# A mixture-of-experts kernel: the order of chunks 4 and 5 in the up products

## What was changed

In the second half of the up products, chunks 4 and 5 now go chunk by chunk over all groups, like chunks 0 to 3. Their slot is given back after the last group of chunk 5. Then chunks 6 and 7 go group by group, as before; the transposes of group 0 still stand before the third group, or after the second where there are two.

```diff
                 pe.wait_ge(t.s_ysb, i * NG + 1)
                 spread_bias(i)
+                for k in range(K_EACH, K_EACH + 2):
+                    if k == K_EACH:
+                        pe.wait_ge(t.s_w1[k // 2], i * 16 + 16)
+                    for g in range(groups):
+                        mm = up(k, g)
+                mm.then_inc(t.s_w1used, 1)
                 for g in range(groups):
                     if g == NG - 1:
                         pe.wait_ge(t.s_slots, i + 4)
                         turn_act(i, 0)
-                    for k in range(K_EACH, KB):
+                    for k in range(K_EACH + 2, KB):
                         if g == 0 and k % 2 == 0:
                             pe.wait_ge(t.s_w1[k // 2], i * 16 + 16)
                         mm = up(k, g)
```

## The computation

```python
h = xb @ w_mlp1[e] + b_mlp1[e]            # 1024 -> 2048: the up products
glu, lin = jnp.split(h, 2, axis=-1)
glu = jnp.minimum(glu, SWIGLU_LIMIT)
lin = jnp.clip(lin, -SWIGLU_LIMIT, SWIGLU_LIMIT)
a = glu * jax.nn.sigmoid(SWIGLU_ALPHA * glu) * (lin + 1)
return a @ w_mlp2[e] + b_mlp2[e]          # 1024 -> 1024: the down products
```

## Where the time went without the edit

| what | value |
|---|---|
| time, median of 3 runs | 1544.01 us (1543.83 to 1544.32) |
| the profiled execution's own time | 1544.37 us |
| its span in the trace | 1542.5 us |
| TensorE matmuls busy | 1405.6 us (91%) |
| VectorE, ScalarE, GpSimd busy | 713.4, 576.9, 332.2 us |
| up products, L1091 | 572.4 us busy, 46.2 us idle before them |
| down products, L1117 | 287.3 us busy, 4.4 us idle before them |
| weight transfers of the experts | 192 of 2048 KB, 19.0 us from issue to landing (median) |

### One profiled run, no edit

How to read it: one execution, slowest core, us unless ns; L and a number is a source line. 1 busy time by engine, 2 the same in 40 slices (tenths; PEclk the granted TensorE clock), 3 DMA queues, 4 the chain that set the end, 5 groups by cost and what they waited for, 6 DMA issues and landing times.

```text
span 1542.5 us, 34091 instructions
## 1 busy us (share of the span) xinstructions
PE 1405.6 (91%) x12913; PEld 745.6 (48%) x12914; DVE 713.4 (46%) x1751; ACT 576.9 (37%) x1096; POOL 332.2 (22%) x222
## 2 busy tenths in 40 slices
PE   6999899899995989999999999999889898999992
PEld 4888676666774334333443443334334333334331
DVE  7999977787215523322232332233223322323237
ACT  4544435655224224322242333333333333223333
POOL 2778786412651000000000000000000000000000
PEclk9999999999998999999999999999999999999996
DMA  4222221111339499999999999999999999999996
GB/s 171 96 95 82 95 82 69 41 42 42 130 131 387 147 363 426 429 428 401 373 409 423 429 429 423 428 427 428 427 428 415 427 415 426 428 392 404 428 420 269
DMA packets 51523, 474.49 MB, mean 308 GB/s; under 512 B 9120, under 2 KB 9504, under 8 KB 26912
## 3 DMA queue, kind: packets, MB, share of 16 engines
q1 hardware_dynamic: 41280, 453.09, 71.1%
q0 software_dynamic: 8480, 16.79, 2.9%
q10 hardware_dynamic: 1728, 4.14, 0.7%
HBM read 470.84 MB, written 16.78 MB: 316 GB/s over the span
## 4 chain that ended last, share of the span: by engine, by line
PE 46%; DMA 19%; issue 1%; DVE 1%; ACT 1%; DVEq 0%; SPq 0%; POOLq 0%; ACTq 0%
PE bank L1091 28%; DMA big<-in_d_w 17%; PE bank L1117 13%; PE bank L1075 1%; PE bank L1103 1%; PE bank L1084 1%; DMA y_rows<-mix,sidx 1%; PE bank L174 0%; PE bank L1067 0%; ACT mix L1049 0%; DMA xT<-y_rows 0%; DVE xT L1364 0%; DVE uT L1358 0%; ACT xT L1056 0%; PE bank L1097 0%
## 5 line engine op out<-in xcount | busy, mean ns | idle before, releaser
L1091 PE MATMUL bank<-big,ring 128*32 128x512 f32 x4992 | 572.4, 605 | 46.2 <-DMA big<-in_d_w 26.9
L1091 PEld LDWEIGHTS bank<-big,ring 128*32 128x32 f32 x4992 | 153.1, 111 | 387.8 <-issue 347.6
L1117 PE MATMUL bank<-big,mix 128*32 128x256 f32 x4992 | 287.3, 381 | 4.4 <-DMA big<-in_d_w 4.3
L1117 PEld LDWEIGHTS bank<-big,mix 128*32 128x32 f32 x4992 | 163.7, 110 | 98.8 <-DMA big<-in_d_w 7.8
L1049 ACT ACTIVATE mix<-bank,sgate 32x256 f32<-32x256 f32 x384 | 178.8, 466 | 66.4 <-PE bank L1117 42.7
L1037 ACT ACTIVATE ring<-ring 128x256 f32<-128x256 f32 x96 | 40.0, 416 | 320.9 <-DVE ring L1257 320.9
L984 POOL DMA_INDIRECT ring<-u_rows,gidx x34 | 34.4, 1011 | 578.5 <-PE bank L1084 565.7
L1034 ACT ACT_TABLE_LOAD x32 | 41.1, 1283 | 253.8 <-PE bank L1075 253.8
L499 PE MATMUL bank<-mix_r,sm_r 128*128 128x512 f32 x304 | 122.1, 402 | 7.4 <-POOL ring_r L238 7.4
L499 PE MATMUL bank<-mix_r,ring_r 128*128 128x512 f32 x320 | 124.9, 390 | 0.0
L499 PE MATMUL bank<-uT_r,sm_r 128*128 128x512 f32 x304 | 118.6, 390 | 0.0
(11 more groups left out here) (284 smaller groups left out, 1710.7 us busy)
## 6 DMA issues: line engine op xcount, KB each, us to landing
big<-in_d_w SPq DMA_DIRECT2D x192, 2048.0 KB, 19.0
ring<-in_d_dense SPq DMA_DIRECT2D x66, 512.0 KB, 3.2
big<-y_rows SPq DMA_DIRECT2D x2, 2048.0 KB, 20.5
xT<-in_d_xT SPq DMA_DIRECT2D x4, 512.0 KB, 5.9
uT<-in_d_x SPq DMA_DIRECT2D x1, 2048.0 KB, 9.6
u_rows<-xT ACTq DMA_DIRECT2D x4, 512.0 KB, 10.5
xT<-y_rows SPq DMA_DIRECT2D x1, 2048.0 KB, 13.8
xT<-y_rows SPq DMA_DIRECT2D x4, 512.0 KB, 5.5
```

The costliest lines, as they stand in the source:

```text
L1091: mm = pe.matmul(halves(bank[g][c * G:(c + 1) * G, :], FC), t.xe[:, k, PLACE[g]:PLACE[g] + G], cols, start=(k == 0), stop=(k == KB - 1), t ...
L1117: mm = pe.matmul(bank[PY[g % 2]][c * G:(c + 1) * G, 0:FC], t.aT[:, g, x, b * G:(b + 1) * G], t.w2[:, b, x, c * FC:(c + 1) * FC], start=(b ...
```

## Expected

Weight transfers were taken to bind most of the expert loop, TensorE in stretches between. A 2.4 us gain per such start, 0.8 us waits per expert and up to 1 us less dry time summed to +0.5 us: 1544.5 us, 1541 to 1549.

## Timing with the edit

About level: a run takes 0.23% more time than it did.

The changed kernel takes 1547.6 us (median of 10 runs, 1545.85 to 1551.13) against 1544.12 us before (10 runs, 1542.5 to 1544.89): a ratio of 1.0023, 95% interval 1.0015 to 1.0031. It is slower by 3.5 us. The profiled execution of after took 1551.13 us (span 1549.3), so it lies 3.5 us above its median; the one of before (span 1542.5) lies at its median.

A forecast was written before the change was run, and what follows sets the result against it.

The forecast's parts named there:

- near nothing: Whole kernel: all terms together give +0.5 us; the case "same" had a chance of 0.6.
- a case to which I had given a chance of 0.24: Slower: the new wait is 1.4 us rather than 0.8, both stretches pay in full: +7 us, 1551.
- the sum: Expert loop: +1.6 us in the first stretch, about 0 in the last, up to 1 us of dry time gone elsewhere.
- The size of the wait: Transposes of group 0: 1.8 us of TensorE's work against VectorE's 2.24 us, about 0.8 us wait in every expert.
- the gain where TensorE waits for chunks 6 and 7: At each such start only 5.36 us of products remain, not 5.36 + 3.57: about 2.4 us gained, net of the new wait.
- The freed slot: Slot of chunks 4 and 5 comes free 3.5 us earlier; worth nothing alone, as a down-weight slot ends the dry spell.
- two stretches without waits for weights: First, five further experts until the last dry release: -2.4 + 5 x 0.8 = +1.6 us; last, three further: about 0.

## Afterwards

### Why the prediction came out as it did

The main cause of the slowdown is a wait that the change made: TensorE needs the activations of group 0 for its transposes 1.8 us of products after that group ends instead of 3.6, and VectorE and ScalarE take 2.24 us for them. TensorE's waits there rose from 5.3 to 27.3 us. With that wait taken away (group 0's transposes read a constant instead, which leaves its activations out) the changed kernel took 0.9977 of the time before, against 1.0023 with it; the same edit in the old order changed nothing that can be measured (1.0003). So the wait costs some 7 us and the new order by itself gains some 4; what was measured, +3.5 us, is about the difference.

- **The forecast.** 1544.5 us, within 1541 to 1549, and "near nothing" as the likeliest case. The time, 1547.6, lies in the range. The change is clear of noise and slower by 0.23%, a case to which I had given a chance of 0.24. That the time fell into the range is in part luck: the sum overrated one gain, and left out losses and gains elsewhere that nearly cancel in the two traces (below).
- **The size of the wait: right.** It was worked out as 0.8 us from VectorE's 2.24 us and the 1.8 us that remain; in the usual case it is 0.83 us in experts of three groups and 0.72 in those of two, and an expert of three groups takes 36.59 us instead of 35.72. That it is paid in full where TensorE sets the pace was right too: how far the changed kernel lags behind the old one at the same expert grows from 3.81 to 8.00 us over the five experts that follow 684 us, where TensorE waits for no transfer.
- **The step that failed: the gain where TensorE waits for chunks 6 and 7.** When they landed TensorE had 5.36 + 3.57 us of products left, and I reckoned that only 5.36 would remain, because the 3.57 us move ahead of the landing and outlast the transfer by just 0.35 us: a gain of 2.4 us, net of the new wait of 0.8. But work that moves ahead of a wait fills no more than the wait, and here that was 1.34 us. From the timeline before:

```profile
647.80 1.92 PE L1091 MATMUL bank<-big,ring 128*32 128x512 f32 x16
651.07 5.36 PE L1091 MATMUL bank<-big,ring 128*32 128x512 f32 x48 [1.34 <-DMA big<-in_d_w]
```

TensorE came to chunks 4 and 5 at 647.80 and did not wait for them, so chunks 4 and 5 of three groups would end at about 653.1, 2 us after the landing and not 0.35. At the other five such places in experts of three groups the wait was 0.85 to 1.13 us. So the net was about 1.34 - 0.83 = 0.5 us (measured: that expert went from 37.27 to 36.60 us), and about nothing at the others. My sum had two stretches without waits for weights, of five further experts after this place and of three near the end, at 0.8 us each. With 0.5 or nothing instead of 2.4 it gives +3.5 us for the first and +2 to +2.5 for the last; the lag grew by 3.5 us in the first (4.48 to 8.00) and by 3.1 in the last (6.92 to 10.04).

- **The freed slot: borne out in that stretch.** I had held that the earlier release of chunks 4 and 5 is worth nothing by itself. The dry spell of the transfers at that release is gone, but the one that a down-weight slot ends has grown: from 747 to 748.5 us no byte moved. TensorE waited for no transfer there before or after.
- **What I had left out.** On the side of loss, the first three experts: TensorE waits there up to 2.00 us for group 0, and the lag grew from 0.66 to 4.48 us. On the side of gain, from about 996 to 1158 us and again in the last expert the lag shrank by 3.2 us each time. There the kernel before waited for weights, also in experts of two groups (4.05 us in some), and after such a long wait its products mostly ran slower too: 48 up products after waits of 3.68 to 3.85 us took 7.05 to 8.12 us instead of 5.36 in three cases of four, at a mean granted clock of 0.65 to 0.76. In the changed kernel the longest wait for chunks 6 and 7 is 1.98 us. With the wait for group 0 taken away, the new order gained 4.1 us on the old one although the waits for weights were alike (33.0 and 33.9 us): the up products took 566.4 instead of 574.2 us, the down products 289.5 instead of 287.4. So most of what the order itself gains is shorter products, as far as one profiled execution of each can tell; my sum had no term for it.
- **The way out.** With the transposes of group 0 behind the third group's products in experts of three groups, all values computed, the kernel took 1539.97 us, a ratio of 0.9979 (0.9969 to 0.9988) to before. The waits of 0.72 us and more in experts of two groups stay there (14.6 us in all).

VectorE is busy for 46% of the span and yet TensorE waits for it. The Trainium skill, page "Perfetto Trace Analysis", section "Optimizing Scalar/DVE Operations", names this case, engines that aren't saturated but cause bubbles on others, and advises breaking up instructions. The 27.3 us bear out the case; no run here broke up instructions, the cover was lengthened instead.

### What to carry to other kernels

When products are reordered around a wait, write down two numbers first: how long the engine waits there now, which bounds what can be gained of the wait, and how much work the new order leaves between a group's end and the first use of what another engine makes of it. If that cover is shorter than the other engine's chain, move the use (here the transposes) behind one more group together with the reordering. Look also at how long the products after a long wait take: here that was most of what the order gained. Letting the use read a constant, in the old order and in the new, tells the price of the wait apart from the worth of the order.

### What the runs showed of the hardware

Products can run slower after a wait, so that it costs more than itself. In the changed kernel TensorE stood still for 1.94 us before 603.12, and the 48 down products that followed took 4.35 us instead of 2.73; the granted clock of that stretch has a mean of 0.63 (PEclk, the column after POOL), between full speed, 2.4 GHz, and half of it. The view by stretches, after:

```profile
601.00:604.00 3.00, 1.06 (x16) 0.98 (x11) 2.27 (x7) 0.42 (x1) 0.00 (x0) 1.00 1.01 431
604.00:608.60 4.60, 4.60 (x52) 2.04 (x51) 2.42 (x7) 0.80 (x2) 1.01 (x1) 0.63 0.97 417
```

The same 48 products took 4.41 us after the wait of 3.29 us near the end of the run in the old order in which VectorE repeated a product of group 0 (1566.03 us). It is not the rule: after a wait of 2.00 us before 631.38 they took 2.73 us, at the full clock.

The up products between 1085 and 1320 us show the same. In the old order (the kernel before, and the same with group 0's transposes reading a constant) TensorE waited eight times there for chunks 6 and 7, 3.68 to 4.03 us each. After seven of these waits the next 48 products took 7.05 to 8.27 us instead of 5.36, at a mean granted clock of 0.64 to 0.76; after one, of 3.85 us, they took 5.36. In the new order (the changed kernel, and the same with that constant) the waits for chunks 6 and 7 of more than 1 us are seven, of 1.86 to 2.13 us, and three of them were followed by 32 products of some 5.3 us instead of 3.64, at 0.68. The mean granted clock of the whole span is 0.972 before and 0.973 after, so the changed kernel was not slowed by the clock as a whole. What decides whether the clock falls after a wait isn't shown.

Scattering one expert's rows took about 10 us in the middle of the weight stream (10.32 and 10.30 us in the chain after, 9.59 before), and 5.11 us for the last expert of the kernel before. Sharing the DMA engines with the weights is not the whole of it: the last scatter of that run with the repeated product took 10.30 us, and from 1534.7 to 1542.5, most of that time, no byte moved on the core's DMA engines. GpSimd's own instruction for that scatter lasted 7.83 us by the trace, against 0.93 for the usual one and 1.30 for the last one before. What it waited for stays open.
